# Holding the residual stream of a two-layer encoder by features instead of by tokens

### Which function is being tuned?

```python
def rmsnorm(x, g):
    xf = x.astype(F32)
    y = xf * lax.rsqrt(jnp.mean(xf * xf, axis=-1, keepdims=True) + EPS)
    return (y * g.astype(F32)).astype(x.dtype)

# each layer:
# (1) p = rmsnorm(x) @ w_in; four mixers on slices of p (neighbourhood attention with a
#     position bias, retention, pooling, gated delta rule); x = x + concat(mixers) @ w_out
# (2) x = x + cross_attention(rmsnorm(x), rmsnorm(mem))
# (3) x = x + moe(rmsnorm(x))          # the best group, then its two best experts
# at the end: rmsnorm(x)

def expert_block(args):
    tok, wt, e = args
    xb = hf[tok]
    y = (jax.nn.silu(xb @ w_gate[e]) * (xb @ w_up[e])) @ w_down[e]
    return y * wt[:, None].astype(y.dtype)
```

### What was edited?

x, its normed copy and the memory tokens are held with features on the partitions and tokens on the free axis; the host lays the inputs out so, and packs the parameters, the gains and the finished position bias into a few arrays. Projections read x times the gain, without the norm's factor, which is multiplied in when the banks are evacuated. The factor is a sum over partitions: ScalarE squares, GpSimd folds four parts into one, TensorE multiplies with a matrix of ones, and GpSimd raises to -1/2. Where a factor has to lie along the free axis it is a row of 256 tokens, repeated on all partitions. The output projections give features as rows. The router reads x directly, and eight transpositions for each half give the experts their token-major copy. Each expert pass gathers the tokens of the next one; the barrier is gone, with separate semaphores for each layer's experts. The position bias, with the band mask added by GpSimd, is added by VectorE. The memory values are computed in eight pieces, spread over the steps of the delta scan.

```diff
+def laid_out(inputs):
+
+    rows = lambda m: np.ascontiguousarray(m)
+    chunked = lambda v: v.reshape(-1, DC, P).transpose(2, 0, 1)
+    feature_first = lambda m: rows(m[0].T.reshape(DC, P, T).transpose(1, 0, 2).reshape(P, DC * T))
+    got = {"x": feature_first(inputs["x"]), "mem": feature_first(inputs["mem"])}
-        x = sb("x", [P, TT, D])
+        xT = sb("xT", [P, DC, T])
-                def feature_major(n, f, rhsT, r, name):
+                def feature_major(n, f, rhsT, r, name, turned_from=None):
 
                     w = ring3(n, 512)
                     b = fill(r)
                     for q in range(2):
                         for ch in range(DC):
+                            if turned_from and q == 0 and ch % 2 == 0:
+                                pe.wait_ge(turned_from[0], turned_from[1] + ch // 2 + 1)
...
+                def sums_over_features(src, with_columns):
+
+                    b = fill("a")
+                    for ch in range(2):
+                        mm = pe.matmul(b[:, 0:T], ones, src[:, ch, :], start=ch == 0, stop=ch == 1)
+                    if with_columns:
+                        for t in range(TT):
+                            for ch in range(2):
+                                mm = pe.matmul(b[:, T + t:T + t + 1], src[:, ch, t * P:(t + 1) * P], ones[:, 0:1], start=ch == 0, stop=ch == 1)
+                    end("a", mm)
...
-                feature_major(U_DQK, 0, xnT, "v", "dqk0")
+                feature_major(U_DQK, 0, xnT, "v", "dqk0", (x_turned, 4 * l))
+                if l == 0:
+                    pe.wait_ge(const_in, 16)
+                pe.wait_ge(mix.summed, 1)
+                sums_over_features(by_chunk(xnf), True)
-                turn_x("memT", mem_n, 1)
                 for n in range(3):
                     unit(U_TOK + n)
                     for t in range(TT):
                         token_major(U_TOK + n, t, xnT, "av"[t], f"tok{n}{t}")
+                    if n == 0:
+                        pe.wait_ge(mix.summed, 2)
+                        sums_over_features(by_chunk(m2[:, :]), False)
...
-                pe.wait_ge(rpb_in, 16 * 16)
-                for h in range(NH):
-                    b = fill("v")
-                    r0 = (h % 2) * HD
+                for f in range(2):
+                    pair = [fill("v"), fill("v", 1)]
                     for t in range(TT):
-                        o = b[:, t * T:(t + 1) * T]
...
-                    end("v", mm, f"ascore{h}")
+                        for par in range(2):
+                            r = slice(par * HD, (par + 1) * HD)
+                            mm = pe.matmul(pair[par][:, t * T:(t + 1) * T], aqkT[r, f, t * P:(t + 1) * P], aqkT[r, 2 + f, :], start=True, stop=True)
+                            if t:
+                                end("v", mm, f"ascore{2 * f + par}")
                 memory_keys(0, 0)
...
+                        memory_values(*pieces[2 * s - 1])
...
                 for name in ("yA", "yB", "yC", "yD"):
                     need(name)
                 for n in range(2):
-                    for t in range(TT):
-                        token_major(U_OUT + n, t, yT, "v", f"x_mix{n}{t}")
...
-                turn_x("xnT", xn, 2)
-                need("xnT")
+                    for f in (0, 2):
+                        feature_major(U_OUT + n, f, yT, "v", f"x_mix{2 * n + f // 2}")
+
+
                 for n in range(2):
                     unit(U_MQ + n)
                     for f in (0, 2):
-                        feature_major(U_MQ + n, f, xnT, "a", "memQ")
+                        feature_major(U_MQ + n, f, xnT, "a", "memQ", None if n or f else (mix.turned, 0))
+                    if n == 0:
+                        pe.wait_ge(mix.summed, 3)
...
+                    for f in (0, 2):
+                        feature_major(U_MO + n, f, attT, "v", f"x_mem{2 * n + f // 2}")
+                def turn_back(g):
+
                     for t in range(TT):
-                        token_major(U_MO + n, t, attT, "v", f"x_mem{n}{t}")
-
-
-                turn_x("xnT", xn, 3)
-                need("xnT")
+                        b = fill("a")
+                        for q in range(4):
...
+                pe.wait_ge(mix.router_ready, 1)
+                pair = [fill("v"), fill("v", 1)]
+                for ch in range(DC):
+                    if ch % 2 == 0:
+                        need(f"x_mem{ch // 2}")
+                    for t in range(TT):
+                        pe.matmul(pair[t][:, 0:36], xT[:, ch, t * P:(t + 1) * P], router_w[:, ch, :], start=ch == 0, stop=ch == DC - 1)
+                sq = by_chunk(xnf)
+                for ch in range(DC):
+                    if ch % 2 == 0:
+                        pe.wait_ge(mix.squares, 9 + ch // 2)
+                    for t in range(TT):
+                        mm = pe.matmul(pair[t][:, 36:37], sq[:, ch, t * P:(t + 1) * P], ones[:, 0:1], start=ch == 0, stop=ch == DC - 1)
+                        if ch == DC - 1:
+                            end("v", mm)
+                turn_back(1)
+
...
+                def gather(waited):
+
                     for g in range(2):
                         for q in range(4):
                             for t in range(TT):
...
+                pe.wait_ge(mix.vec_evac, count["v"])
+                pe.wait_ge(moe.sel_built, 1)
+                gather(False)
+                pe.wait_ge(mix.np_ready, 2)
...
+                    pe.wait_ge(moe.sel_built, it + 1)
+                    gather(True)
+                    pe.wait_ge(moe.hid_ready, it)
...
+                    for i in range(4):
+                        pe.wait_ge(moe.y_ready[i // 2], it)
+                        if i < 2:
+                            pe.wait_ge(moe.xg_ready[i], it + 1)
+                        for q in range(2):
+                            ch = 2 * i + q
+                            mm = pe.matmul(bank[(0, 1, 2, 5)[i]][:, q * T:(q + 1) * T], y_e[:, ch * P:(ch + 1) * P],
+                                           selwT.rearrange("p t k -> p (t k)"), start=True, stop=True)
+                        mm.then_inc(moe.scattered[i], 1)
-                pe.drain().then_inc(layer_done, 1)
-                pe.wait_ge(layer_go, l + 1)
-                pe.sem_inc(layer_seen, 1)
...
-                        if mask:
-                            taken(v.tensor_tensor(prob[:, h], bv, again(c("band"), TT), ALU.add))
+                        if neighbourhood:
+                            taken(v.tensor_tensor(prob[:, h], bv, bias[:, :, h, :], ALU.add))
                         else:
-                            taken(v.tensor_copy(prob[:, h], bv))
+                            taken(v.tensor_tensor(prob[:, h], bv, wide(col_rstd[:, 0, :], T), ALU.mult))
...
                     b = take()
-                    taken(v.tensor_copy(conv_in[:, 2 * f:2 * f + 2, 2:T + 2], b[:, :].rearrange("p (c t) -> p c t", c=2)))
+                    taken(v.tensor_tensor(conv_in[:, 2 * f:2 * f + 2, 2:T + 2], b[:, :].rearrange("p (c t) -> p c t", c=2), again(row, 2), ALU.mult))
...
+                v.tensor_scalar(stat2, stat, EPS, None, ALU.add).then_inc(mix.qk_sums, 1)
+                v.wait_ge(mix.qk_rstd, 1)
...
+                    v.tensor_tensor(q3, q3, wide(stat[:, 8 * t:8 * t + 8], HD), ALU.mult).then_inc(mix.qk_ready, 1)
+                v.wait_ge(mix.qk_ready, 2)
+
+                v.wait_ge(mix.bias_ready, 2)
                 scores(True)
...
                 def add_to_x():
-                    for n in range(2):
-                        for t in range(TT):
-                            b = take()
-                            o = x[:, t, n * 512:(n + 1) * 512]
-                            taken(v.tensor_tensor(o, o, b[:, :], ALU.add))
+                    for i in range(4):
+                        b = take()
+                        o = xTf[:, 512 * i:512 * (i + 1)]
+                        taken(v.tensor_tensor(o, o, b[:, :], ALU.add))
 
                 add_to_x()
-                norm(x, xn, 2)
-                take_turned(xnT, 1)
...
+            def turn(i, k, sem):
+
+                for ch in (2 * i, 2 * i + 1):
+                    ins = s.mul(xnT[:, ch, :], xT[:, ch, :], gains[:, k, ch:ch + 1])
+                ins.then_inc(sem, 1)
+
+            def square(i, src, junk, sem):
+
+                part = slice(512 * i, 512 * (i + 1))
+                s.activation(junk[:, part], src[:, part], ACT.Square, scale=D ** -0.5).then_inc(sem, 1)
+
...
-                taken(s.copy(projv[:, 0, 0:512], b[:, :]))
+                taken(s.activation(row_rstd[:, :], b[:, 0:T + TT], ACT.Identity, bias=eps[:, 0:1]))
+                s.wait_ge(mix.rstds, 1)
+                for t in range(TT):
+                    b = take()
+                    taken(s.mul(projv[:, t, PG_D:PW], b[:, 0:PW - PG_D], token_rstd[:, t:t + 1]))
+                s.wait_ge(mix.mem_in, 16)
+                for i in range(4):
```

(203 more changed lines are left out.)

785 lines of the change are left out of this document (376 added, 409 removed).

### Where does the old version spend its time?

The page is one execution under the profiler, slowest core; times in us unless marked ns, Lnnn a source line. Parts: engine busy times, 40 slices in busy tenths (PEclk is TensorE's granted clock), DMA queues, the critical chain, the costliest instruction groups (busy, mean ns, idle before and its releaser), DMA issues.

```text
span 1728.2 us, 21445 instructions
## 1 busy us (share of the span) xinstructions
PE 1331.1 (77%) x9080; PEld 772.3 (45%) x9080; DVE 364.6 (21%) x847; ACT 221.9 (13%) x421; POOL 43.9 (3%) x39
## 2 busy tenths in 40 slices
PE   6999989986676675677589998989676766775764
PEld 5567845743331332233174787456433322331331
DVE  1345531222110111011013547112301110111011
ACT  1222200201110010011102212002010100110011
POOL 0001100000000000000000011000000000000000
PEclk9999989988878888878889999999788888888887
DMA  8931115534999999999966211345279999999995
GB/s 217 310 119 50 52 51 193 199 141 193 421 422 422 422 422 422 422 421 422 382 156 242 98 59 43 127 143 217 97 298 420 422 422 422 421 422 422 422 422 218
DMA packets 120250, 483.74 MB, mean 280 GB/s; under 512 B 36592, under 2 KB 36720, under 8 KB 70640
## 3 DMA queue, kind: packets, MB, share of 16 engines
q1 hardware_dynamic: 120176, 482.71, 70.6%
HBM read 481.64 MB, written 1.05 MB: 279 GB/s over the span
## 4 chain that ended last, share of the span: by engine, by line
PE 43%; DMA 39%; issue 12%; DVE 4%; SPq 2%; DVEq 0%; ACT 0%; POOL 0%; POOLq 0%
DMA ring<-in_w_down 23%; DMA ring<-in_w_up 15%; PE bank L370 11%; PE bank L361 8%; PE bank L772 5%; PE bank L570 4%; PE bank L741 4%; PE bank L755 2%; PE bank L783 2%; SPq L1498 1%; PE bank L352 1%; PE bank L715 1%; PE bank L405 1%; PE bank L440 1%; PE bank L441 1%
## 5 line engine op out<-in xcount | busy, mean ns | idle before, releaser
L755 PE MATMUL bank<-ring,m 128*32 128x512 f32 x2048 | 262.2, 666 | 116.0 <-DMA ring<-in_w_up 116.0
L772 PE MATMUL bank<-ring,m 128*32 128x512 f32 x1024 | 174.0, 842 | 117.2 <-DMA ring<-in_w_down 117.2
L755 PEld LDWEIGHTS bank<-ring,m 128*32 128x32 f32 x2048 | 73.5, 121 | 292.4 <-issue 292.4
L741 PE MATMUL bank<-m,xn 128*128 128x128 f32 x512 | 126.4, 426 | 45.0 <-DVE m L1188 45.0
L772 PEld LDWEIGHTS bank<-ring,m 128*32 128x32 f32 x1024 | 46.4, 147 | 232.7 <-issue 232.7
L741 PEld LDWEIGHTS bank<-m,xn 128*128 128x128 f32 x512 | 123.4, 335 | 56.8 <-DVE m L1188 56.8
L361 PE MATMUL bank<-xnT,ring 128*128 128x256 f32 x576 | 131.2, 391 | 5.9 <-DVE xnT L838 3.6
L361 PEld LDWEIGHTS bank<-xnT,ring 128*128 128x128 f32 x576 | 113.0, 197 | 24.4 <-DVE xnT L838 3.1
L370 PE MATMUL bank<-ring 128*128 128x512 f32 x256 | 115.1, 610 | 0.0
L1200 DVE TENSOR_TENSOR x<-x,bank 128x512 f32<-128x512 f32 x64 | 44.0, 688 | 335.0 <-PE bank L783 335.0
L1195 DVE TENSOR_TENSOR m<-m,bank 128x512 f32<-128x512 f32 x16 | 11.0, 688 | 373.4 <-PE bank L755 373.4
(11 more groups left out here) (279 smaller groups left out, 1112.1 us busy)
## 6 DMA issues: line engine op xcount, KB each, us to landing
ring<-in_w_up SPq DMA_DIRECT2D x64, 2048.0 KB, 30.2
ring<-in_w_gate SPq DMA_DIRECT2D x64, 2048.0 KB, 25.9
ring<-in_w_down SPq DMA_DIRECT2D x64, 2048.0 KB, 23.6
ring<-in_w_in SPq DMA_DIRECT2D x12, 2048.0 KB, 15.5
ring<-in_mem_w_k SPq DMA_DIRECT2D x4, 2048.0 KB, 8.6
ring<-in_mem_w_v SPq DMA_DIRECT2D x4, 2048.0 KB, 7.9
ring<-in_w_out SPq DMA_DIRECT2D x4, 2048.0 KB, 8.7
ring<-in_mem_w_q SPq DMA_DIRECT2D x4, 2048.0 KB, 7.7
```

The source lines that it names most:

```text
L741: mm = pe.matmul(bank[g][:, q * P:(q + 1) * P], xn_by_row[:, t, 4 * g + q, :], sel[:, t, :], start=t == 0, stop=t == TT - 1)
L755: mm = pe.matmul(bank[3 + part][e * SLOTS:(e + 1) * SLOTS, :], xg[:, ch, e * SLOTS:(e + 1) * SLOTS], w[e // 2][:, e % 2, q * DE:(q + 1) * ...
L772: mm = pe.matmul(bank[6 + n][e * SLOTS:(e + 1) * SLOTS, :], hidT[:, c4, e * SLOTS:(e + 1) * SLOTS], w[e // 2][:, e % 2, at:at + 512], star ...
```

### How fast was the old version?

| what | value |
|---|---|
| median of 3 runs | 1726.13 us (1725.93 to 1728.39) |
| the profiled execution: time, span | 1729.95 us, 1728.2 us |
| TensorE matmuls busy in the span | 1331.1 us (77%) |
| VectorE, ScalarE, GpSimd busy | 364.6, 221.9, 43.9 us |
| TensorE busy in 100-200, 200-300, 300-400 us | 94.62, 89.59, 82.34 us |
| the same stretches: granted clock | 0.97, 0.91, 0.86 |
| 600-800 us (experts of layer 0): TensorE busy, DMA | 133.49 of 200 us, 422 GB/s |
| bytes moved by DMA | 483.74 MB, mean 280 GB/s |

### What happened to the run time?

Run time stayed within half a per cent, up by 0.49%.

The changed kernel takes 1734.92 us (median of 5, 1734.28 to 1735.81) against 1726.13 us before (median of 5, 1723.28 to 1728.75): a ratio of 1.0049, 95% interval [1.0035, 1.0064]. It is slower by half a per cent; 1713 us was forecast. The spans of the two profiled executions differ by less, 1733.1 against 1728.2 us, as the one before was itself at 1729.95 us, 3.8 us over its median.

A forecast was written before the change was run, and what follows sets the result against it. TensorE was taken to bound the mixer half, the weight stream the expert half. Sum: -7 -13.5 -52 +21 +39 = -12.5 us, from 1726 to about 1713 us, range 1685 to 1738.

The forecast's parts named there:

- The price of a row: GpSimd's reciprocal root costs 0.157 us a column, so a row of 256 tokens takes an estimated 41 us instead of 0.7.
- The end: After the last addition, the final norm has nothing to hide its row of 256: +39 us.
- The first half's front: First matmul to memory ready: 112 us against keys at 101 before, two roots in series on GpSimd; +10.5 us per layer.
- The border of the layers: Between a layer's last addition and the next projection, which now follows the scatter: -13.5 us.
- The start: Layer 0's first matmul, waiting for small transfers until 18.74 us, starts at 11.5 with packed inputs: -7 us.
- The step that failed: From the keys' first matmul to the experts' first gather, three savings (-10, -7, -9) in each layer: -52 us for two.
- The norm and transposes ahead of the memory queries: Between keys and expert gather, this work is lost from each layer: -7 us.
- routing and gather: Ahead of the experts, part of routing and of the 7.91 us gather is lost from each layer: -9 us.
- The term that failed: Waits in the delta scan and about 4 us before the probabilities turn are lost from each layer: -10 us.
- The strongest way to the other side: VectorE starts late and waits for the head norm's root before attention scores: 15 us more per layer, 1743 us; slower 0.21.
- The expert halves: The weight stream (422 GB/s) sets the pace there, so work taken from inside expert passes does not count.

### Why the prediction failed: five powers were priced rightly, the gains around them were not

The main cause of the outcome is GpSimd's power over rows of 256 or 258 tokens, 41.1 to 41.5 us for each of five. With all five rows computed on ScalarE (Ln, then Exp with scale -0.5) and nothing else changed, the kernel takes 1652.34 us instead of 1734.92. So the rest of the change is worth 4.2%, or 72.6 us (1724.91 us before beside it; ratio 0.9575, interval [0.9556, 0.9595]), and the powers, against the same roots on ScalarE, take 82.6 us, more than all of it. The forecast had these powers in its sum; the miss lies mostly in the gains that were set against them.

**The price of a row: right.** 0.157 us a column, from the rows of 2 and 16 columns, was carried to 256 and gave 41 us; 41.1 to 41.5 were measured.

**The end, +39 us: right.** It came to +40.2 (12.5 to 52.7 us behind the last addition). With the final row alone on ScalarE the kernel took 1696.14 us.

**The first half's front, from the first projection to the memory keys, +10.5 a layer: right in mechanism, a little small.** It came to +13.5 and +11.0. With no power in the way the keys start 95.6 us behind the first projection; 95 was the forecast. The roots, one behind the other on GpSimd, hold it in two places: 10.0 us ahead of the memory's sum and 5.5 to 6.6 us ahead of the keys. The memory row alone moved to ScalarE gave 17.7 us, the input row alone 24.8.

**The border of the layers, where the projection now follows the last scatter, -13.5: right** (-13.9). **The start, -7:** -5.0, as the first weights let TensorE begin at 13.78 us, not 11.5.

**The step that failed: -26 us in each layer between the keys and the expert products.** It came to -22.8 and -17.4. Of the 17.4 us between the forecast sum (-12.5) and the difference of the two traces (+4.9), 11.8 stand here; the front adds 3.5, the start 2.0 and the end 1.2, and the border and the expert halves give 1.1 back. The forecast had three terms here. The norm and transposes ahead of the memory queries, put at -7, gave -7.4 and -7.2; routing and gather, put at -9, gave -10.1 and -8.2. The term that failed is the first one, -10 for waits in the delta scan and about 4 us before the attention probabilities are transposed: from the keys to the end of the mixers' output projection 165.0 us passed before and 160.3 after in layer 0, 163.7 and 161.7 in layer 1, so 4.7 and 2.0 us were won. The scan, with the rest up to that end, gave 5.7 and 6.1 us; from the keys to the scan's first product (214.38 us before and 223.97 after in layer 0, 1069.80 and 1056.02 in layer 1) nothing was won, and 1.0 and 4.1 us were lost.

There the forecast counted work taken from TensorE, and did not ask what VectorE owes at that place. The pooling's products (3.67 and 1.08 us) were moved from ahead of the retention output's transposes to behind them, and TensorE then waited there 5.97 us for VectorE's retention norm, where it had waited 1.99. From the end of the retention's products to those transposes 9.7 us passed before and 8.9 after, and VectorE works through that stretch after the change without a pause longer than 0.1 us: the removed work turned into waiting. The wait is 5.97 us with the final row, the memory's, the input's or all of them on ScalarE, so the roots don't cause it. With 7.1 us of memory keys put ahead of those transposes, in the kernel with all rows on ScalarE, the wait there went, 2.3 us of it came back one step later, and the time fell from 1652.34 to 1645.2 us.

The other part of the miss is the clock. The forecast priced waits by their length. After the wait of 6.6 us ahead of the keys in layer 0 the granted clock is 0.50, the lower of its two levels (1.2 of 2.4 GHz); the last column but two of each row shows it:

```profile
core 0: us, PE busy (x) PEld busy (x) DVE busy (x) ACT busy (x) POOL busy (x), PEclk, DMA share, GB/s
...
122.00:128.50 6.50, 0.00 (x0) 0.00 (x0) 4.47 (x4) 0.00 (x0) 6.42 (x4) 0.72 0.44 164
128.50:130.00 1.50, 1.44 (x3) 1.17 (x4) 0.00 (x0) 0.00 (x0) 1.50 (x3) 0.50 0.00 0
130.00:131.50 1.50, 1.50 (x5) 1.23 (x4) 0.00 (x0) 0.00 (x0) 1.50 (x1) 0.50 0.00 0
131.50:133.00 1.50, 1.50 (x8) 1.28 (x8) 0.94 (x3) 0.00 (x0) 0.49 (x1) 0.95 0.00 0
...
176.00:178.00 2.00, 2.00 (x6) 1.57 (x5) 1.90 (x3) 0.00 (x0) 0.00 (x0) 0.50 0.00 0
```

So the same 32 records of keys take 9.77 us behind one wait and 9.51 behind the next in layer 1, where both took 7.07 before; in layer 0 they take 8.69 and 8.96, where they took 7.07 and 8.01. With the retention wait longer by 4.0 us that is 4.0 + 2.7 + 2.4 = 9.1 us in layer 1 and 4.0 + 1.6 + 1.0 = 6.6 in layer 0, about what is missing from the 10 us (8.0 and 5.3). That the two sums fit is an account, not a proof; what the runs show is that with the memory row on ScalarE the keys ran in 7.17 us, and that the swapped keys did too. The Trainium skill, "TensorE: Matmul & The Clock Gate", Part 1, says that an idle array falls back to 1.2 GHz; the trace agrees, with 0.50 behind each of these waits.

**The strongest way to the other side** was a time of 1743 us by a late VectorE, held by the head norm's root behind the memory work on GpSimd, 15 us more on each layer. VectorE did wait 5.5 us for that root, until 132.02 us in layer 0, but TensorE came to the attention probabilities' transposes (146.31 us) without a wait. The time did end on that side, but by smaller gains: the front itself gave only 3.5 us more than forecast in both layers together.

**The expert halves** were rightly put at no change: 912.0 and 911.4 us, bound by the weights, although their gather had moved a pass ahead. What that move alone does elsewhere was not tried.

### What carries over to other kernels?

Price an elementwise function by its columns in the new layout before changing the layout: a per-token factor that was 2 columns became 256, the same on all partitions, and the cost grew with it. Where work is taken from the engine that sets the pace, look for the next event of another engine that it must wait for; the gain ends there, and independent work moved ahead of that wait brings it back. And price a wait above its length when TensorE's granted clock falls in it, as it did here behind waits of 5.5 to 10 us.

### What did the runs show of the hardware?

- GpSimd's power takes 697 ns for 2 columns, 1636 for 8, 2898 for 16 and 41126 for 256: 0.16 us for each further column, over two orders of size. Its plain multiplication takes 1281 ns for 512 columns, 2.5 ns each, so the power costs some 64 times as much. The Trainium skill, "GPSIMD Engine Reference", section 3.1, puts a two-input tensor_tensor at about 2.6 cycles an element; at its 1.2 GHz that is an estimated 2.2 ns, near the plain operation of this trace and far from the power.
- A change of table on ScalarE between Ln and Exp costs the 1.28 us of the load and next to nothing more (final row alone on ScalarE): Ln ends at 1686.15, the load runs from 1686.17, Exp starts at 1687.46. The Trainium skill, "ScalarE: Activation LUTs", "What ACT_TABLE_LOAD costs", adds a drain of about 1380 ns to a load of 1283 ns; the load agrees, the drain is not to be seen here, and the measurement decides.
- Packing the parameters and laying out the inputs cut the DMA packets under 512 bytes from 36592 to 4032, and the bytes stayed (483.74 and 483.24 MB). The first projection, which waits for its weights in both kernels, starts 5.0 us earlier; packing and the new order of the first transfers were not tried apart. The bandwidth of the expert halves is 422 GB/s in both.
